# Attention rows: reciprocals for two rows at once, and orders by pairs of rows

### Which function is being tuned?

```python
sc = jnp.einsum("btgrd,btjgd->btgrj", qb, ks).astype(jnp.float32) * scale
sc = jnp.where(valid[:, :, None, None, :], sc, -jnp.inf)
pr = jax.nn.softmax(sc, axis=-1).astype(vs.dtype)
return jnp.einsum("btgrj,btjgd->btgrd", pr, vs)
...
o_att = sparse_attention(q, k, v, q_idx, k_idx, w_idx) * jax.nn.silu(z_att)
```

### Which lines change?

VectorE's `invert` and POOL's raise work on pairs of rows (128x2 in place of 128x1), 32 times each in place of 64. `invert` of a pair waits for the exponentials of both rows. ACT's and VectorE's lists are rewritten by pairs p: `exps` 2p+1, `high` 2p-1, `exps` 2p+2, `high` 2p on ACT; `mask` 2p+2, `invert` p, `low` 2p-1, `out`, `mask` 2p+3, `low` 2p on VectorE. PE's and the DMA queue's lists and all buffers stay as they were.

```diff
             def high(m):
...
-                act.wait_ge(raised, m + 1)
+                act.wait_ge(raised, m // 2 + 1)
...
-            for m in range(-3, n_jobs):
-                if 0 <= m + 1 < n_jobs:
-                    high(m + 1)
-                if m + 3 < n_jobs:
-                    exps(m + 3)
+            for p in range(-1, n_jobs // 2 + 1):
+                for work, m in ((exps, 2 * p + 1), (high, 2 * p - 1), (exps, 2 * p + 2), (high, 2 * p)):
+                    if 0 <= m < n_jobs:
+                        work(m)
...
         def _(pool):
-            for m in range(n_jobs):
-                s = m % 4
-                pool.wait_ge(inverted, m + 1)
-                nc.gpsimd.tensor_scalar(rs[:, s:s + 1], rs[:, s:s + 1], P_UP, None, ALU.mult).then_inc(raised, 1)
+            for p in range(n_jobs // 2):
+                s = 2 * p % 4
+                pool.wait_ge(inverted, p + 1)
+                nc.gpsimd.tensor_scalar(rs[:, s:s + 2], rs[:, s:s + 2], P_UP, None, ALU.mult).then_inc(raised, 1)
...
-            def invert(m):
-                s = m % 4
-                dve.wait_ge(exped, m + 1)
-                v.reciprocal(rs[:, s:s + 1], rs[:, s:s + 1]).then_inc(inverted, 1)
+            def invert(p):
+                s = 2 * p % 4
+                dve.wait_ge(exped, 2 * p + 2)
+                v.reciprocal(rs[:, s:s + 2], rs[:, s:s + 2]).then_inc(inverted, 1)
...
-            for m in range(-3, n_jobs + lag + 1):
-                if m + 3 < n_jobs:
-                    mask(m + 3)
-                if 0 <= m + 2 < n_jobs:
-                    invert(m + 2)
-                if 0 <= m + 1 < n_jobs:
-                    low(m + 1)
-                done = m - lag - 1
-                if m == n_jobs:
+            last_group = len(groups) - 1
+            for p in range(-1, 2 * last_group + lag + 2):
+                if 2 * p + 2 < n_jobs:
+                    mask(2 * p + 2)
+                if 0 <= p < n_jobs // 2:
+                    invert(p)
+                if 0 <= 2 * p - 1 < n_jobs:
+                    low(2 * p - 1)
+                g, here = divmod(p - lag - 1, 2)
+                if g == last_group - 1 and not here:
                     dve.wait_ge(w_high, 1)
...
-                if done == n_jobs - 1:
+                if g == last_group:
...
-                if done >= 0 and done % shared == shared - 1:
-                    out(done // shared)
+                if g >= 0 and not here:
+                    out(g)
+                if 2 * p + 3 < n_jobs:
+                    mask(2 * p + 3)
+                if 0 <= 2 * p < n_jobs:
+                    low(2 * p)
```

### What does the profiler show before the change?

One profiled execution on the slowest core, in us unless ns is written; L12 is line 12 of the kernel. 1 busy time (PEld: TensorE's weight loads), 2 busy tenths in 40 slices (PEclk: granted clock), 3 DMA queues, 4 the chain that ended last, 5 costly groups with the idle time before them and its releaser, 6 DMA issues. The chain is left out here.

```text
span 2609.4 us, 49274 instructions
## 1 busy us (share of the span) xinstructions
PE 2410.7 (92%) x19407; PEld 1250.0 (48%) x19407; DVE 1598.0 (61%) x2638; ACT 1128.4 (43%) x1817; POOL 789.7 (30%) x911
## 2 busy tenths in 40 slices
PE   5999996899799997799999988889999999999999
PEld 3555644455455554345444434344444544544544
DVE  7787776222222223666599999636757747847863
ACT  6110454232223333655656558414734724815720
POOL 2012021433333332342454422001612702603502
PEclk9999997999999999899999999899999999999999
DMA  8677657899999998320112249632001020020133
GB/s 252 185 268 234 242 165 291 294 408 409 408 409 376 407 408 324 104 65 25 45 37 97 97 112 189 209 114 81 9 33 73 9 75 31 9 97 17 66 121 129
DMA packets 213403, 451.70 MB, mean 173 GB/s; under 512 B 112225, under 2 KB 122337, under 8 KB 204769
## 3 DMA queue, kind: packets, MB, share of 16 engines
q1 hardware_dynamic: 171360, 368.02, 39.6%
q0 software_dynamic: 22768, 43.14, 5.1%
q10 hardware_dynamic: 19088, 37.91, 4.1%
HBM read 371.07 MB, written 58.94 MB: 165 GB/s over the span
## 5 line engine op out<-in xcount | busy, mean ns | idle before, releaser
L2905 POOL TENSOR_TENSOR group_words<-group_words 128x1024 f16<-128x1024 f16 x64 | 153.9, 2427 | 377.3 <-PE i_pj L146 368.1
L1600 PE MATMUL m_gu<-arena,m_xT 128*32 128x256 f32 x2880 | 231.2, 386 | 6.6 <-DMA arena<-in_moe_w_up 6.6
L1685 DVE TENSOR_TENSOR m_xT<-m_xm,row_gain 128x256 f32<-128x256 f32 x89 | 38.0, 427 | 306.9 <-PE m_gu L1600 306.8
L144 PE MATMUL i_pj<-hT,group_words 128*128 128x512 f16 x384 | 146.2, 381 | 13.6 <-DVE group_words L368 8.2
L1600 PEld LDWEIGHTS m_gu<-arena,m_xT 128*32 128x32 f32 x2880 | 117.3, 111 | 65.3 <-issue 15.5
L1655 ACT ACTIVATE m_sg<-m_gu 64x256 f32<-64x256 f32 x88 | 33.6, 382 | 261.9 <-PE m_gu L1600 261.9
L145 PE MATMUL i_pj<-hT,group_words 128*128 128x512 f16 x384 | 146.3, 381 | 0.0
L144 PE MATMUL s_pj<-hT,arena 128*128 128x512 f16 x368 | 141.2, 384 | 5.5 <-issue 5.4
L146 PE MATMUL i_pj<-hT,group_words 128*128 128x512 f16 x384 | 146.1, 380 | 0.0
L145 PE MATMUL s_pj<-hT,arena 128*128 128x512 f16 x368 | 140.8, 383 | 0.0
L146 PE MATMUL s_pj<-hT,arena 128*128 128x512 f16 x368 | 140.7, 382 | 0.0
(11 more groups left out here) (657 smaller groups left out, 6625.0 us busy)
## 6 DMA issues: line engine op xcount, KB each, us to landing
arena<-in_moe_w_down SPq DMA_DIRECT2D x17, 2048.0 KB, 26.4
arena<-in_moe_w_up SPq DMA_DIRECT2D x16, 2048.0 KB, 23.1
arena<-in_moe_w_gate SPq DMA_DIRECT2D x16, 2048.0 KB, 25.4
x_tok<-in_ada_w ACTq DMA_DIRECT2D x8, 2048.0 KB, 11.9
conv_y<-in_moe_w_gate SPq DMA_DIRECT2D x7, 2048.0 KB, 29.2
conv_y<-in_moe_w_up SPq DMA_DIRECT2D x7, 2048.0 KB, 16.4
hT<-in_moe_w_gate SPq DMA_DIRECT2D x6, 2048.0 KB, 26.7
hT<-in_moe_w_up SPq DMA_DIRECT2D x6, 2048.0 KB, 20.2
```

Of the source, the lines that this page charges most:

```text
L144: nc.tensor.matmul(out, lhsT=lh, rhs=rh, start=start, stop=False)
L1600: last = nc.tensor.matmul(gu_ps[tile(j), 0:FFN // 2], lhsT=xT[:, c % 2, c // 2, :], rhs=expert_unit(k, e, part)[:, c, halves[i]], start=c ...
L1685: nc.vector.tensor_tensor(xT[:, :, :, :], xm[:, :, :, :], of_rows(shift), ALU.add).then_inc(xt_sb, 1)
L2905: return tuple(k.nc.gpsimd.tensor_tensor(k.y_U[:, t % 2, n], k.adt_parts[:, n, t, heads].unsqueeze(2).to_broadcast([P, HPG, P]), k.upto16. ...
```

### How long did it take before?

| | before |
|---|---|
| median of 3 runs | 2611.58 us (2609.6 to 2612.11) |
| profiled execution | 2611.07 us, span 2609.4 us |
| scores of the stage, first start | 1532.5 us |
| `mask`, first and last start | 1535.0 and 1651.5 us |
| last `out` of a group, start | 1656.53 us |
| VectorE reciprocals (L2681) | x64, 10.1 us busy, 158 ns each |
| POOL raises (L2655) | x64, 31.2 us busy, 488 ns each |
| ACT waits for `mask` (1532 to 1655 us) | 14.8 us, 28 times |
| VectorE `low` waits for ACT `high` | 4.0 + 3.5 + 0.2 us |
| VectorE `mask` waits for scores | 7.4 us, 7 times |
| ACT `high` waits for transposes | 3.6 + 0.9 us |
| ACT `high` waits for POOL | 0.4 us |

### What was predicted before the run?

The prediction took VectorE to set the pace in the attention stage (about 124 of 2609 us), with PE close behind. Its terms, 4.4 + 0.7 - 2.2 = +2.9 us, gave 2614.5 us, range 2607 to 2620 us.

### What happened to the run time?

The kernel needs nearly the same time, 0.28% more.

| | before | after |
|---|---|---|
| median of 7 runs each | 2610.98 us (2608.77 to 2612.11) | 2615.84 us (2612.51 to 2622.03) |
| ratio, 95% interval | | 1.0028 (1.0019 to 1.0037) |
| profiled execution, its span | 2611.07 us, 2609.4 us | 2622.03 us, 2620.3 us |
| first `mask` to last `out`, starts | 1535.01 to 1660.79, 125.8 us | 1533.53 to 1669.69, 136.2 us |

The changed kernel is slower: its median is 4.9 us (0.19%) higher, and the ratio, which is estimated from all the runs and not from the two medians, says 0.28%. (The last of the 16 `out`s of the kernel before starts at 1660.79 us; the 1656.53 us given ahead of the prediction is the start of the fifteenth.) The changed kernel's profiled execution was the slowest of the seven, so its trace shows more of the loss (10.4 us in the attention stage) than the medians do.

A forecast was written before the change was run, and what follows sets the result against it.

The forecast's parts named there:

- Late transposes hold up PE: Attention stage: transposes come about 2.3 us later against PE's order, so PE may hold up scores; 0.7 us, a guess.
- `mask` waits for the `low` just ahead of it: VectorE, attention stage: the mask must wait for the low just issued, costing 0.11 us a row on 40 wide rows, 4.4 us.
- 0.03 us behind an own instruction: VectorE: where it waits for its own last instruction, the next starts 0.03 us late.
- sentence for the other side: VectorE: reciprocals cost 0.16 us each, 5.1 us in all; own-low wait hidden behind ACT; kernel ends at about 2606 us.
- 32 reciprocals saved: VectorE, attention stage: 32 of 64 reciprocals go away, each saving 0.07 us, 2.2 us in all.

### Why was the prediction right in its sign and range, and wrong in its reasons?

The prediction was 2614.5 us with 2607 to 2620, and 2615.84 us came: a loss of 2.9 us forecast, of 4.9 us measured. By the ratio (1.0028, 1.0019 to 1.0037) the change is rather slower by over 0.2%, to which the prediction gave 0.32, than within 0.2%, to which it gave 0.53; the medians lie 0.19% apart. That the total is near is luck: one term was set far too low and one too high, and the errors went against each other.

- **Late transposes hold up PE: set at 0.7 us, "a guess". This is the step that failed, and it is the main cause.** The prediction said that the `low` of a group's last row, and with it the transposes, comes a row later, and that PE may hold up the scores a little. The changed order on VectorE does put `low` of each row behind one more `mask`. PE's list still takes the values of a group after the scores of the seventh row behind that group's last one, so DMA and PE have one row less of VectorE's work to hide behind, and nine times in 16 groups `mask` of a group's last row waits for its scores: 14.8 us in the changed kernel's trace, 0.3 to 3.1 us each time, against 3.6 us (five times) before. The prediction saw the mechanism, saw that PE already waited 0.31 us there, and did not add up the loop. It could have: in the trace of before, the values of the second group start 5.3 us after the `low` of its last row and take 5.3 us, the next scores 1.2 us, 11.8 us in all against 11.7 us of work that VectorE has meanwhile. A loop without slack that loses a row of cover (about 2.3 us) has to show it. Shown by two runs: with only PE's values moved a row earlier the kernel before went from 2609.43 to 2623.01 us (ratio 1.0045, 1.0030 to 1.0059), with 13.9 us of these waits; with the values moved a row later the changed kernel went to 1.0011 of before (1.0002 to 1.0020), from 1.0028 and 1.0034, with 0.3 us of them. Taking it out is thus worth 0.17 to 0.23%, 4.4 to 6.0 us, most of what the change lost, though the ratios come from different occasions. In runs beside each other, the changed kernel with the values a row later and a fifth score buffer took 5.9 us less than the changed kernel, and the fifth buffer alone had gained nothing.
- **`mask` waits for the `low` just ahead of it: set at 0.11 us a row on 40 rows, 4.4 us.** The wait is there and costs twice as much a row: the start of `mask` goes from 0.08 us before the end of `low` to 0.14 us after it, 0.22 us a row. (The prediction took its 0.03 us behind an own instruction from two like instructions of the stage before; this pair has 0.14.) Its price is smaller than was set: the kernel before with this wait alone took 2612.07 us against 2609.43 us (ratio 1.0006, 0.9998 to 1.0015), because `low` had waited 7.7 us for ACT and `mask` 3.6 us for scores, and the new gaps took the place of 4.7 us and 2.1 us of that. The prediction's sentence for the other side (the wait is hidden, since `low` was held up by ACT anyway) was right in the main on this point. The Trainium skill, on the page "VectorE: DVE Perf Modes", section "The DRAIN you can't avoid", reports of a chain of eight copies that a semaphore after each "costs nothing extra here". Carried over to this pair of instructions, the wait would add nothing; the traces here do not agree with that, with a gap of -0.08 us without it and +0.14 us with it.
- **32 reciprocals saved: set at 0.07 us each, 2.2 us.** About right for VectorE's list: the durations of the reciprocals and the gaps ahead of them fall by 2.8 us in the trace, as a reciprocal of two columns takes the same 0.16 us. Where masks wait for scores, this time is lost again in the wait, and no run shows it in the total.

What stays open: the changed kernel with the values a row later and a fifth score buffer, which takes the wait for the own `low` away, still takes 1.0010 of before (1.0001 to 1.0018), though its stage is 0.9 us shorter in the one trace. That trace has the rest behind the stage: from the last `out` to the end it takes 952.8 us, where the kernel before takes 948.6 us. The five traces with the changed lists have 950.0 to 952.8 us there, the three with the old lists 945.7 to 948.7 us. Two places make 3.7 us of the 4.2: one about 480 us behind the last `out`, where PE has just waited 2.16 us (1.80 us with the old lists), the other about 750 us behind it, where PE has just waited 0.94 and 1.09 us (the same in all). The mean granted clock of 10 us there is 0.83 at either place, and 1.00 in the kernel before. At each place it fell (to means of 0.83 to 0.87) in four of the five traces with the changed lists and in none of the three with the old ones. Whether the change brings this about is not shown by one trace of each kernel.

### What carries over to other kernels?

When one engine's list is reordered, count for every other engine how many rows of work now lie between a producer and the consumer that its unchanged list reaches; if a loop through DMA and PE has no slack (latency + product time + next scores against the work that covers it), one row less is paid, here in nine of 16 groups. Move the consumer's place along with the producer's, as moving the values by one row did here. A gap that every row pays costs only what is left after the waits that it replaces, so look at what the engine waited for behind it.

### What did the runs show that was not expected?

Waiting of PE is paid a second time when its clock falls. In the changed kernel with a fifth score buffer PE stood idle for 2.28 us ahead of the first group's values, and the timeline of PE has its products 0.43 us apart at first (1557.61 to 1558.04) and 0.21 us apart later:

```profile
1557.23 0.58 PE L144 MATMUL a_o<-arena,conv_y 128*128 128x512 f16 x1 [2.28 <-DMA arena<-a_rows]
1557.61 0.63 PE L145 MATMUL a_o<-arena,conv_y 128*128 128x512 f16 x1
1558.04 0.63 PE L146 MATMUL a_o<-arena,conv_y 128*128 128x512 f16 x1
...
1564.11 0.38 PE L145 MATMUL a_o<-arena,conv_y 128*128 128x512 f16 x1
1564.32 0.38 PE L146 MATMUL a_o<-arena,conv_y 128*128 128x512 f16 x1
```

The windows of the same kernel give the granted clock of the idle stretch, of the products, and of what follows:

```profile
1555.00:1557.20 2.20, 0.00 (x0) 0.00 (x0) 2.20 (x6) 2.03 (x3) 1.02 (x1) 0.74 1.12 209
1557.20:1565.40 8.20, 8.17 (x25) 3.13 (x26) 4.64 (x8) 5.39 (x7) 1.32 (x2) 0.65 1.16 203
1565.40:1570.00 4.60, 4.60 (x26) 2.40 (x25) 3.48 (x7) 2.34 (x4) 0.14 (x1) 1.00 0.35 68
```

0.65 is a mean of 0.5 (1.2 GHz) for the larger part and 1 (2.4 GHz) for the rest. The 24 products took 8.1 us (1557.23 to 1565.35), where the kernel before took 5.3 us for them (1554.14 to 1559.48), 2.8 us less, and `mask` of row 11 then waited 4.4 us for the scores behind them. The two distances agree with the start-to-start times of 426.7 and 215.7 ns that the Trainium skill gives for 512 columns on the page "TensorE: Matmul & The Clock Gate", section "Part 1: The HAM clock gate". It also happened in some groups of the changed kernel: the 12 products of its tenth group took 4.1 us where the kernel before took 2.7 us; the kernel before has such a group too, its twelfth (3.7 us for 9 products). The changed kernel's times spread more widely (2612.51 to 2622.03 us, before 2608.77 to 2612.11 us), and PE's mean granted clock in each execution goes with them: 0.973 at 2612.51 us, 0.971 in the next three, 0.969 in the last three (2619.92 to 2622.03 us). With the fifth buffer it is 0.971 to 0.973 in the three executions of 2615.49 to 2618.42 us and 0.964 to 0.968 in the four of 2625.38 to 2631.79 us; its trace, with the lost 2.8 us, is one of the four. That fits falls of the clock as what sets the executions of one kernel apart, but no run changes the clock alone, so the cause is not shown.
